# One core, a two-layer decoder step: values turned in slot ten of a pair, sample queries copied on chip, the first output slab used in the attention's tail, and the first round's input blocks in another order

## The diff under test

Four things are changed. The turn of the next pair's values moves from the seventh to the tenth step's slot of a pair and stands last in it, on TensorE and on ScalarE. The sample queries are copied by VectorE from the staged tile into `qs`, where they were loaded back from `qT_scratch` by a DMA. GpSimd divides the first output slab before the third output part of the last pair, and TensorE uses it for column group 0 in slot NATT+1 and for group 1 in slot NATT+3, ahead of the loop of output products. In the first round of each feed-forward part only the S2 blocks (4 where there were 12) are made before the round; the S1 and S3 blocks follow within the first down products, and the sum for S4 is spread over them step by step.

```diff
 def transposed_in(slot):
-    events = [("values", 0)] if slot == 1 else []
-    if slot < NATT and not ATT[slot].sample and ORDINAL[slot] % PER_PAIR == 6 and ATT[slot].pair + 1 < PAIRS:
-        events.append(("values", ATT[slot].pair + 1))
+    events = []
...
-    return events
+    return events + values_turned_in(slot)
+def values_turned_in(slot):
+    if slot == 1:
+        return [("values", 0)]
+    if slot < NATT and not ATT[slot].sample and ORDINAL[slot] % PER_PAIR == 9 and ATT[slot].pair + 1 < PAIRS:
+        return [("values", ATT[slot].pair + 1)]
+    return []
...
 # SyncE
-            sp.dma_start(qs[:, :, :], qT_scratch.rearrange("(j p) t -> p j t", p=P)[:, :, TP:T]).then_inc(q_new, 16)
...
 # GpSimd
                 for out in range(PAIRS // 2 * j, PAIRS // 2 * (j + 1)):
                     part = out % (PAIRS // 2)
+                    if j == PAIRS - 1 and part == 2:
+                        split(0)
...
-            split_pairs((N_O + 4) // 2)
+            split(1)
+            split_pairs((N_O + 4) // 2 - 1)
...
 # ScalarE
-            def s_blocks(gi, ks):
+            def s_blocks(ks):
                 for k in ks:
-                    for s in (S1, S2, S3):
-                        s_hi(s, k)
-            def s_last_block():
+                    s_hi(S2, k)
+            def s_last_blocks():
+                for k in range(4):
+                    s_hi(S1, k)
+                    s_hi(S3, k)
                 for k in range(4):
                     s_hi(S4, k)
+                sums.up(16)
...
 # VectorE
                 for k in ks:
-                    for s in (S1, S2, S3):
-                        s_rest(s, k)
+                    s_rest(S2, k)
...
-                    if first and u % 5 == 2 and u < 20:
-                        s_last_sum(u // 5)
-                    elif first and u % 5 == 1 and u > 5:
-                        s_rest(S4, u // 5 - 1)
+                    if first and u < 8:
+                        s_rest(S3 if u % 2 else S1, u // 2)
+                    elif first and u % 4 < 3:
+                        s_last_sum(u // 4 - 2, u % 4)
+                    elif first:
+                        s_rest(S4, u // 4 - 2)
...
-            stage_tiles(HD ** -0.5)
+            for j in range(PAIRS):
+                staged_tile(j % 2, HD ** -0.5)
+                dve.wait_ge(unit_free, units.at())
+                did(nc.vector.tensor_copy(qs[:, j, :], stage[:, j % 2, TP:T]))
...
-            dve.wait_ge(q_new, 16)
             query_blocks(0)
...
 # TensorE
                 if first:
-                    blocks_done(12)
+                    blocks_done(4)
                 four(X2, 1, block_of(S2), True, True).then_inc(unit_done, 1)
...
                 pe.wait_ge(unit_free, x3)
+                if first:
+                    blocks_done(12)
                 four(X3, 3, block_of(S3), True, True).then_inc(unit_done, 1)
...
+                for event in values_turned_in(slot):
+                    turned_over(event)
+                if slot == NATT + 1:
+                    at_slab[0] = slab()
+                    pe.wait_ge(o_lo, PAIRS * PAIRS // 2 - 2)
+                    unit_in(bank[0], at_slab[0], 0, RING)
+                elif slot == NATT + 3:
+                    pe.wait_ge(o_lo, PAIRS * PAIRS // 2 - 1)
+                    unit_in(bank[1], at_slab[0], 1, RING)
...
-            products(N_O)
+            unit_in(bank[2], at_slab[0], 2, RING)
+            at_slab[0] = slab()
+            for g in range(G):
+                unit_in(bank[G + g], at_slab[0], g, RING)
+            at_slab[0] = slab()
+            for g in range(G):
+                unit_in(banks.next(), at_slab[0], g, G)
+            product_x()
+            with pe.Fori(0, N_O // 2 - 2) as i, looped(i, N_O // 2 - 2, sl=(slabs, 2), un=(units, 6)):
+                product_x()
+                product_x()
```

More of the change, by code:

```diff
@@ L365, in yoco_step @@
         kv_new = sem("kv_new")
-        q_new = sem("q_new")
         page_in = [sem("page_in0"), sem("page_in1")]
@@ L1036, in s_hi @@
             def s_hi(s, k):
-                act.wait_ge(sx_sum, sums.up())
+                act.wait_ge(sx_sum, sums.at() + (12 + k if s == S4 else 3 * k + s) + 1)
                 nc.scalar.activation(s_block(s, 0, k), s_sum(s, k), ACT.Copy).then_inc(sx_hi, 1)
-            def s_blocks(gi, ks):
+            def s_blocks(ks):
                 for k in ks:
-                    for s in (S1, S2, S3):
-                        s_hi(s, k)
-            def s_last_block():
+                    s_hi(S2, k)
[3 more added lines that the diff above has]
+                    s_hi(S3, k)
                 for k in range(4):
                     s_hi(S4, k)
+                sums.up(16)
             def first_copied():
@@ L1081, in ffn @@
                 hi_parts(0)
-                s_blocks(gi, (0, 1))
+                s_blocks((0, 1))
                 gate_groups(ACT.Silu)
-                s_blocks(gi, (2, 3))
+                s_blocks((2, 3))
                 hi_parts(1)
@@ L1088, in ffn @@
                     if isinstance(i, int):
-                        s_last_block()
+                        s_last_blocks()
                     units.up(KT * G)
@@ L1277, in _ @@
                 for event in transposed_in(slot):
-                    if event[0] != "outputs":
+                    if event[0] == "values":
+                        continue
+                    if event[0] == "weights":
                         copy_turned(event)
@@ L1296, in _ @@
                         .then_inc(o_raw, 1)
+                for event in values_turned_in(slot):
+                    copy_turned(event)
                 if slot - 1 in LAST_UNIT.values():
@@ L1339, in evac, with add_unit @@
                         .then_inc(unit_free, 1)
-            def add_unit(n, g, ringed=True):
+            def add_unit(n, g, ringed=True, b=None):
                 dve.wait_ge(unit_done, units.up())
-                b = banks.next() if ringed else bank[(units.n - 1) % G]
+                if b is None:
+                    b = banks.next() if ringed else bank[(units.n - 1) % G]
                 nc.vector.tensor_tensor(h[:, n, cols(g)], h[:, n, cols(g)], b[:, 0:GW], ALU.add)\
@@ L1614, in s_blocks, with s_last_sum @@
                 for k in ks:
-                    for s in (S1, S2, S3):
-                        s_rest(s, k)
-            def s_last_sum(k):
+                    s_rest(S2, k)
+            def s_last_sum(k, step):
                 t = s_sum(S4, k)
[L1621 to L1624, removed]
+                if step == 0:
+                    did(nc.vector.tensor_tensor(t, flat(s_block(S2, 0, k)), flat(s_block(S2, 1, k)), ALU.add))
+                elif step == 1:
+                    did(nc.vector.tensor_tensor(t, t, flat(xh[:, k + 4, cols(0)]), ALU.add))
+                else:
+                    nc.vector.tensor_tensor(t, t, flat(xl[:, k + 4, cols(0)]), ALU.add).then_inc(sx_sum, 1)
+                    sums.up()
             def evacuated():
@@ L1901, in _ @@
                 dve.wait_ge(h_back[n], 16)
-                add_to_h(n)
+                for g in range(G):
+                    add_unit(n, g, b=bank[G * n + g] if n < 2 else None)
             dve.wait_ge(h_back[KT - 1], 16)
@@ L2308, in ple, with unit_in @@
                     packs[0] += 1
+            def unit_in(b, slot, g, back):
+                wait(pe, unit_free, units.up() - back)
+                for k in range(KT):
+                    last = exact(b[:, 0:GW], slot, k, xh[:, k, cols(g)], xl[:, k, cols(g)], k == 0, k == KT - 1)
+                last.then_inc(unit_done, 1)
             def products(n, order=None, sums=False):
@@ L2449, in _ @@
                 for event in transposed_in(slot):
-                    turned_over(event)
+                    if event[0] != "values":
+                        turned_over(event)
                 if 0 <= slot - 3 < NATT and not ATT[slot - 3].sample:
```

## The computation

```
h += Mixer(RMSNorm(h)); h += SwiGLU(RMSNorm(h)); h += (p @ W_pe) * sigmoid(RMSNorm(h) @ W_pg)
layer 0: Mixer = gated linear recurrence (8 heads of 128)
after layer 0: K, V = split(RMSNorm_kv(h) @ W_kv)          # 16 heads of 64
layer 1: Mixer = stick-breaking attention with these K, V:
    z = q k / 8 + bias;  log_1mb = log_sigmoid(-z) where k_pos < q_pos
    tail = reversed exclusive cumsum(log_1mb);  a = exp(log_sigmoid(z) + tail)
    mix = (a @ v) @ w_b_o                                   # samples: 1024 cached positions, paged
y = RMSNorm_final(h)
```

## The kernel as it stood

| | |
|---|---|
| median of 3 runs | 3283.97 us (3282.44 to 3286.45) |
| the profiled execution's own time | 3297.12 us |
| its span | 3295.2 us |
| TensorE matmul busy | 3102.0 us, 94% of the span |
| TensorE weight load busy | 2921.3 us, 89% |
| VectorE busy | 1859.8 us, 56% |
| GpSimd busy | 1559.9 us, 47% |
| ScalarE busy | 702.6 us, 21% |
| mean granted clock of TensorE | 0.967 |
| DMA | 241.37 MB, mean 73 GB/s |

### Its profile

How to read it: one execution, slowest core, us unless ns; L and a number is a source line. 1 busy time by engine, 2 the same in 40 slices (tenths; PEclk the granted TensorE clock), 3 DMA queues, 4 the chain that set the end, 5 groups by cost and what they waited for, 6 DMA issues and landing times. The chain is left out here.

```text
span 3295.2 us, 60341 instructions
## 1 busy us (share of the span) xinstructions
PE 3102.0 (94%) x24038; PEld 2921.3 (89%) x24038; DVE 1859.8 (56%) x2717; ACT 702.6 (21%) x1177; POOL 1559.9 (47%) x1376
## 2 busy tenths in 40 slices
PE   7999999978999999999999988889999999999998
PEld 7888898868999999999999955656989999999997
DVE  4665655668656555566521346665176565555665
ACT  3111112024101100113300135555041011001142
POOL 4222121213678777872333333422336787778722
PEclk9999999989999999999999988999999999999999
DMA  3111111101111111121122456566111111111112
GB/s 105 47 40 47 47 33 48 39 35 39 39 52 38 57 45 51 39 69 39 45 92 96 148 186 216 209 212 223 53 41 39 52 38 57 45 51 39 66 42 72
DMA packets 74665, 241.37 MB, mean 73 GB/s; under 512 B 11138, under 2 KB 20354, under 8 KB 74114
## 3 DMA queue, kind: packets, MB, share of 16 engines
q1 hardware_dynamic: 66722, 214.85, 18.9%
q10 hardware_dynamic: 7776, 24.11, 1.9%
HBM read 212.59 MB, written 26.35 MB: 73 GB/s over the span
## 5 line engine op out<-in xcount | busy, mean ns | idle before, releaser
L1935 PE MATMUL psum<-xh,wh 128*128 128x352 f32 x3392 | 1121.9, 331 | 36.3 <-POOL wl L701 18.7
L1940 PE MATMUL psum<-xh,wl 128*128 128x352 f32 x3392 | 1099.3, 324 | 0.0
L1939 PE MATMUL psum<-xl,wh 128*128 128x352 f32 x3392 | 1099.1, 324 | 0.0
L699 POOL CAST wh<-raw 128x512 fp32r<-128x512 f32 (+1 forms) x340 | 273.5, 804 | 1103.4 <-PE psum L1935 1086.0
L1935 PEld LDWEIGHTS psum<-xh,wh 128*128 128x128 f32 x3392 | 646.4, 191 | 56.4 <-issue 36.4
L1939 PEld LDWEIGHTS psum<-xl,wh 128*128 128x128 f32 x3392 | 647.9, 191 | 2.5 <-issue 0.5
L1940 PEld LDWEIGHTS psum<-xh,wl 128*128 128x128 f32 x3392 | 645.7, 190 | 0.0
L701 POOL TENSOR_TENSOR wl<-raw,wh 128x512 fp32r<-128x512 f32 (+1 forms) x340 | 577.9, 1700 | 27.2
L1935 PE MATMUL psum<-ah,wh 128*128 128x352 f32 x1248 | 417.7, 335 | 46.8 <-DVE h L1344 23.1
L1939 PE MATMUL psum<-al,wh 128*128 128x352 f32 x1248 | 410.3, 329 | 0.0
L1940 PE MATMUL psum<-ah,wl 128*128 128x352 f32 x1248 | 409.6, 328 | 0.0
(11 more groups left out here) (246 smaller groups left out, 4132.5 us busy)
## 6 DMA issues: line engine op xcount, KB each, us to landing
raw<-in_wstream SPq DMA_DIRECT2D x180, 512.0 KB, 3.3
h<-in_kT_cache SPq DMA_DIRECT2D x64, 512.0 KB, 5.1
h<-in_v_cache SPq DMA_DIRECT2D x64, 512.0 KB, 5.1
work<-in_wstream SPq DMA_DIRECT2D x40, 512.0 KB, 4.0
h<-in_xT SPq DMA_DIRECT2D x3, 1408.0 KB, 11.6
out_kT_out<-work ACTq DMA_DIRECT2D x8, 528.0 KB, 2.7
out_vT_out<-work ACTq DMA_DIRECT2D x8, 528.0 KB, 2.7
qT_scratch<-work ACTq DMA_DIRECT2D x8, 528.0 KB, 2.7
```

The source lines that it names most:

```text
L699: nc.gpsimd.tensor_copy(hi, src).then_inc(split_hi, 1)
L1935: ins = mm(out, wh[:, slot, ws], mh, start=first, stop=False, skip_group_check=resumed)
L1939: mm(out, wh[:, slot, ws], ml, start=False, stop=False, skip_group_check=resumed)
L1940: return mm(out, wl[:, slot, ws], mh, start=False, stop=last, skip_group_check=resumed)
```

## Timing with the edit

New time over old: 0.9928, so faster.

The changed kernel took 3263.23 us (median of 5 runs, 3257.25 to 3269.23), beside 3286.45 us for the kernel before in the same session (5 runs, 3282.44 to 3292.02). The ratio is 0.9928, with a 95% interval of 0.9909 to 0.9948: faster by some 23 us, half of what was forecast, and above the range of 3220 to 3260 us. Timed again later, beside the experiments, its ratio was 0.9912 (0.9886 to 0.9937).

The account below looks back on a forecast made before the run. The prediction took TensorE, busy 94% of the span, to bound the kernel. Terms of 27 (values), 5 (queries), 6 (tail) and 10 us (feed-forward) sum to 48 us, discounted by 4: 3240 us, range 3220 to 3260.

Parts of the forecast that it names:

- Moving the turn of the values: Attention: with the turn three steps later, TensorE's 22.6 us of waits for GpSimd's differences go, with slow clock; 27 us.
- removed stalls uncover others: Whole kernel: a discount of 4 us on the 48 us sum, for stalls uncovered by those removed.
- page unit: Attention, seventh step: three of seven pairs wait for just-loaded pages, keep a stall and slow clock, gain about 3 us each.
- The slow clock behind a wait: Attention: around one such wait the granted clock is 0.73 for 19 us, some 4 us more of the same work.
- Queries copied on chip: Sample queries: of 9.8 us of waits not all comes back, as ScalarE's first gates await the same stores; 5 us.
- The tail, two product units drawn ahead: Tail: two units of about 3.9 us each fill 5.35 us of idle and a slow restart; 6 us.
- The first round of the feed-forward parts: Feed-forward: two waits of 9.4 us in all go, with some 2 us of slow clock each; counted as 10 us.
- this crowding: Feed-forward: VectorE has about as much to do per down unit as TensorE, which may cost 2 us.

## Looking back

### Why the gain was half the forecast: the moved turn uncovered two other waits for the same work

The direction was right, and the size was twice too large: 3240 us with a range of 3220 to 3260 us was forecast, 3263.23 us was measured, against 3286.45 us before. The forecast gain was 48 us less 4; the measured one is 23 us. Of the 48, 27 were for moving the turn (the transposition) of the next pair's values to a later slot, which gave 7 to 11 us; the other three parts, 21 us in the forecast, came to 17.6 us by the traces.

**Moving the turn of the values: 27 us forecast, 7 to 11 us measured. This is the step that failed.** The turn waited 22.6 us in six slots for differences of the values that GpSimd makes, and the prediction held that ten microseconds later they would be there. They were: no wait of the turn is left. From the second scores to the last output copy the attention took 379.3 us before and 376.2 us after, with 4.1 us of a moved product inside; a second profile of the changed kernel had 372.7 us. So 7.2 to 10.7 us were gained. With the turn alone put back, the attention took 385.7 us, 9.5 and 13.0 us more than in the two profiles. The times don't tell the two kernels apart: with the turn put back the ratio to the kernel before was 0.9932 (0.9912 to 0.9952), with it moved 0.9928 and, in a second session, 0.9912. The term was also added up wrongly: 3 us in each of three pairs, 13 us of wait, 10 us of slow clock and 3 us of copies are 35 us, not 27.

The main cause is that GpSimd's work for the next pair was awaited in three places, and the turn was only the first of them. The second is ScalarE's copy of a pair's second output: it needs the only output buffer, which GpSimd frees after the next pair's keys, queries and values. In the kernel before, the turn's wait stood ahead of it and covered it: there ScalarE waited only for TensorE before this copy (7.6 us in eight times). In the changed one ScalarE waited 28.7 us in six pairs for GpSimd's division, and TensorE 9.0 us behind ScalarE. The prediction didn't name this place. It took off 4 us in all because removed stalls uncover others, where 25 us of waits were uncovered. The third is a page unit (four loads of the samples' cached pages) that SyncE issues behind the row of values: 16.0 us of waits. The prediction did name this one, in three of seven pairs, and left those pairs a gain of 3 us each, which was too much. Taken from first output copy to first output copy, the time of each pair was:

| pair | 2 | 3 | 4 | 5 | 6 | 7 |
|---|---|---|---|---|---|---|
| before, us | 52.0 | 46.5 | 45.9 | 45.6 | 52.4 | 47.3 |
| changed, us | 48.9 | 47.6 | 49.2 | 42.1 | 49.1 | 47.8 |
| changed, two output buffers, us | 42.2 | 47.5 | 48.3 | 41.6 | 42.2 | 46.7 |
| changed, pages earlier, us | 50.9 | 44.1 | 48.1 | 48.8 | 50.8 | 44.0 |
| changed, two output buffers and pages earlier, us | 41.5 | 39.9 | 44.7 | 41.1 | 42.2 | 39.6 |

The third, fourth and seventh pair, in which the page unit is used at the seventh step, gained nothing and lost 1.1, 3.3 and 0.5 us. The second, fifth and sixth gained 3.1 to 3.5 us each, where the forecast had put 23 us of wait and clock on these and one more.

That this is the cause was shown by taking the two waits away. A second output buffer alone brought the ratio to the kernel before from 0.9912 to 0.9871, and the gain lies in the second and the sixth pair, where TensorE had waited 3.7 and 4.9 us for the output copy. A page unit issued ahead of the row of values alone brought nothing (0.9906). It shortened the third, fourth and seventh pair by 3.5, 1.1 and 3.8 us, but lengthened the other three by 2.0, 6.7 and 1.7 us: the row of values, behind four page loads, took 6.2 us to land where it had taken 3.2, GpSimd finished the differences 2.2 to 6.1 us later behind the pair's first output copy, and so the output buffer came free later. TensorE's wait for the output copy rose to 26.2 us. Both together brought 0.9814, an attention shorter by 36 us, and a granted clock of 0.99 where the changed kernel had 0.94.

Both with the turn put back at its old place made the kernel as slow as before or slower, 1.0017 (1.0004 to 1.0030), with 43.5 us of waiting for the differences, since there the turn itself waits for the row that the page loads hold up. With the late turn and both waits gone the attention is 39 us shorter than in the kernel before (379.3 to 340.0 us), though it has the moved product unit inside. So the 27 us that the prediction looked for can be had, but only with the turn moved and the two other places no longer waiting. What the second buffer brings with the turn at its old place was not run.

The mechanism is near to one in the Trainium skill, "Perfetto Trace Analysis", section "Optimization Strategy": a gap that repeats on the engine that should be saturated can mean too few buffers. The traces agree for one half: the second buffer took away 9.0 us of such waits. The page waits, 14.4 us in that run, were a matter of the order of issue.

**The slow clock behind a wait.** The prediction counted slow clock behind a stall as part of each wait's price. That holds: the granted clock over the attention was 0.93 before, 0.94 after, and 0.99 without the waits, and with both waits gone 15 of the 38 us saved in it are TensorE's busy time. The clock's part was hardly won in the changed kernel, where five stalls of 3.7 to 6.0 us stood in the attention. The Trainium skill, "TensorE: Matmul & The Clock Gate", section "What's actually happening", says that the array runs at either full or half clock depending on how busy it has lately been. The traces agree: the same page product took 1.94 us after a stall of 5.42 us in the changed kernel, and 1.08 us without one in the kernel with both waits gone.

**Queries copied on chip: 5 us forecast, 4.7 us measured.** The time from the start of the first prompt scores to that of the second went from 13.9 to 9.2 us, and the idle time inside it from 9.8 to 6.4 us. The step was that the sample queries are copied on chip and no longer loaded back. As the prediction had it, ScalarE's first gates wait for the staged stores and not for the queries. In the changed kernel (ScalarE, then TensorE):

```profile
1919.53 1.28 ACT L1254 ACT_TABLE_LOAD   x1 [6.13 <-DMA qT_scratch<-work]
```

```profile
1921.24 0.58 PE L2398 MATMUL psum<-wh,ah 64*128 64x256 f32 x2 [6.38 <-ACT work L1254]
```

**The tail, two product units drawn ahead: 6 us forecast, 6.6 us measured.** From the last output copy to the addition of the third product unit it went from 18.5 to 7.8 us, of which 4.1 us are the unit that moved into the attention. The second early unit starts at once behind the last values, where 5.35 us of idle had been:

```profile
2296.27 1.10 PE L2465 MATMUL psum<-work 128*64 128x128 f32 x16
...
2297.30 0.43 PE L1958 MATMUL psum<-xh,wh 128*128 128x352 f32 x1
```

**The first round of the feed-forward parts: 10 us forecast, about 6 us measured.** Both waits of 4.7 us went, with their restarts: in the second layer the way from the last output addition to VectorE's reading of the product with S2 was shortened by 7.6 us (60.2 to 52.6). But VectorE then has an addition and a part of a block for each of the 24 down units, and gave 3.4 us back until its reading of the product with S3 (26.8 to 30.2). The prediction named this crowding and gave it 2 us; it cost 3.4 us in this layer. Its amounts for this part, 9.4 us of waits and twice 2 us of clock less these 2, make 11.4 us, of which it counted 10. In the first layer the net was 2.1 us. Two stretches of the changed kernel's second layer (stretch, length, PE, PEld, DVE, ACT, POOL, clock, DMA share, GB/s) show it, VectorE busy 9.59 and 8.87 of 10 us, and TensorE down to 8.13:

```profile
2454.00:2464.00 10.00, 9.30 (x54) 8.23 (x53) 9.59 (x19) 1.00 (x2) 4.08 (x4) 1.00 0.00 0
2464.00:2474.00 10.00, 8.13 (x49) 7.48 (x48) 8.87 (x18) 1.00 (x2) 3.82 (x5) 1.00 0.16 54
```

The four parts sum to 7.2 + 4.7 + 6.6 + 6.3 = 24.8 us in the first pair of profiles, of 27.7 us between their spans (3295.2 and 3267.5); the medians lie 23 us apart. The feed-forward, query and tail parts were not undone on the chip by themselves; their sizes are readings of the two traces.

### What to carry to other kernels

When a wait for a late producer is to be moved, list everything else that stands behind that producer, in its own program and in the queues that wait for it, with the time at which each is wanted once the wait is gone: behind a wait of 22.6 us stood two others that the list of waits showed as 0.4 us and not at all, and that became 25 us once it was gone. A remedy for one wait can lengthen another: the page loads moved ahead took 13.6 us of page waits away and brought nothing (0.9906 against 0.9912), because they held up a load that the output copy hung on; with a second output buffer, which takes that load off the path, the two brought 32 us. So test remedies together before one is called useless. And a reordering is good or bad by what is on the path at the time: the page loads moved ahead and the second buffer made the attention 22 us longer with the early turn and 36 us shorter with the late one.

### What was not expected of the hardware

The DMA had more room than the prediction feared: with the waits gone it moved 236 GB/s over the attention instead of 213, and TensorE's waits for pages were 2.1 us in all. But the order of issue told: a row of values of 512 KB, issued right behind four page loads of the same size, took 6.1 to 7.0 us to land in the six pairs, where it took 3.0 to 3.4 us in the changed kernel, without them ahead. Apart from that, one stage of the program that the variants share took up to 11 us more or less from one execution to another (the attention's first scores came at 1905.31 and 1912.05 us in two profiles of the same kernel, and at 1916.53 us in the one with the turn put back), nearly half of what the whole change brought; only the length of the stage at hand told the parts apart.
